# A hybrid decoder layer on eight cores: order of requests at two stage boundaries, a mask on 128 rows, and the order of norm and rotation

### What does this kernel compute?

```python
D_MODEL, BATCH, SEQ = 1024, 16, 2048            # retention 4 heads (dk 128, dv 256, chunk 128)
# NSA: 8 heads in 2 groups, dk 64, blocks of 64, top 8, window 512; D_FF 2816, CONV_W 3
h = rmsnorm(x, norm_mix)
proj = h @ w_in                                  # 1024 x 6424, split into 14 parts
y_a = retention(rq, rk, rv, rg, ret_gn_g) @ w_ret_o
y_b = nsa(nq, kcr, vcr, ksl, vsl, kwn, vwn, ngate, ...) @ w_nsa_o
#   nsa: compressed blocks (mask cmask: block end <= t) + 8 selected blocks + window,
#   each a softmax with the head's slope times distance, mixed by sigmoid gates
x = x + (sigmoid(ga) * y_a + sigmoid(gb) * y_b) @ w_out
a, b = split(rmsnorm(x, norm_ffn) @ w_up)        # 1024 x 5632
x = x + (gelu(conv_b + causal_conv3(a, conv_w)) * b) @ w_down
out = rmsnorm(x, norm_final)
```

### What was edited?

Four parts. In retention, the norm of the next tile goes ahead of the rotation and of the second key projection in the list. At attention's start the window keys and values of sequence 1 are requested first, then the position rows of tile 0, then the mask, which now has 128 rows in memory and is requested for 128 partitions, then the rows of tile 1, the selection keys and values of sequence 1, and the rest; TensorE no longer waits for the zeroing ahead of its first product, and the zeroing counts in two steps. In attention's last tile six more chunks of w_up are requested: 12 and 13 after the last query product, 8 to 11 after the last pair. In the ConvFFN the x rows of tile 1 are requested at the start with those of tile 0, and so ahead of w_up and w_down, and w_up's requests there begin at chunk 14.

```diff
@@ -98,7 +98,8 @@
     c["c_ehot"] = (-30000.0 * (np.arange(32)[:, None] == (t[None, :] // 64))).astype(f).astype(bf)
     tt = (128 * np.arange(16)[:, None] + np.arange(128)[None, :])
     cm = (pc[:, None, None] <= tt[None, :, :]).astype(f)
-    c["c_cmask"] = np.ascontiguousarray(cm.reshape(127, 16 * 128)).astype(bf)
+    c["c_cmask"] = np.zeros((128, 16 * 128), bf)
+    c["c_cmask"][0:127] = cm.reshape(127, 16 * 128).astype(bf)
     kb = np.arange(128)
     c["c_caus"] = (kb[:, None] <= kb[None, :]).astype(f).astype(bf)
     c["c_far"] = (kb[:, None] > kb[None, :]).astype(f).astype(bf)
@@ -324,12 +325,12 @@
             if 1 <= t < NTL - 1:
                 fill += [("sq", t + 1, 0), ("sq", t + 1, 1)]
             fill += [("key", t, 0), ("val", t, 0), ("val", t, 1)]
+            new = project(t + 1) if 1 <= t < NTL - 1 else []
+            if new:
+                fill += [("xn", t + 1, 0), ("xn", t + 1, 1)]
             if t >= 1:
                 fill += [("rot", t - 1, 1)]
             fill += [("key", t, 1)]
-            new = project(t + 1) if 1 <= t < NTL - 1 else []
-            if new:
-                fill += [("xn", t + 1, 0), ("xn", t + 1, 1)]
 
             ya = [("ya", t - 1, cc) for cc in range(4)] if t >= 1 else []
             fill += ya[0:1] + new[0:1] + ya[1:3] + new[1:2] + ya[3:4] + [("ga", t, 0)] + new[2:] + [("ga", t, 1)]
@@ -1041,6 +1042,9 @@
             begin, end = prologue(n + 1) if n + 1 < NTL else [], epilogue(n - 1) if n else []
             if 4 <= n < 8:
                 waiting.append((("ldw", n), "SP", 0.0, []))
+            if n == NTL - 1:
+                waiting.append((("ldn", n), "SP", 0.0, [("q", n, 1, 1)]))
+                waiting.append((("ldk", n), "SP", 0.0, [("A",) + p for p in self.pairs[n]]))
             run(pairs_of(n), begin, end)
         run([], [], epilogue(NTL - 1))
         settle_others(1e9)
@@ -1166,7 +1170,6 @@
                     else:
                         pe.wait_ge(s_gd, gd[ev])
 
-            pe.wait_ge(s_zero, 1)
             for lab in order:
                 kind, n = lab[0], lab[1]
                 b = n % 2
@@ -1310,10 +1313,10 @@
             dve = Lane(eng, s_dve)
             for bb in range(2):
                 for g in range(2):
-                    eng.memset(QTs[bb][g][(64, 0)[g]:(96, 64)[g], :, :], 0.0)
+                    ins = eng.memset(QTs[bb][g][(64, 0)[g]:(96, 64)[g], :, :], 0.0)
+                ins.then_inc(s_zero, 1)
             for k in range(2):
-                ins = eng.memset(SELB[k][:], 0.0)
-            ins.then_inc(s_zero, 1)
+                eng.memset(SELB[k][:], 0.0)
             eng.memset(KWT[1][0][64:96, :], 0.0)
             eng.memset(KST[1][1][32:64, :], 0.0)
             eng.memset(KWT[1][1][0:64, :], 0.0).then_inc(s_kz[1], 1)
@@ -1486,22 +1489,31 @@
                         eng.dma_start(out=QTs[n % 2][g][AROW[g], :, sub * 128:(sub + 1) * 128], in_=qaug[g * 4:(g + 1) * 4, :, c0:c0 + 128]).then_inc(s_qa[n % 2], 16)
 
             halves(hTs[0], self.hT_scr, 0, s_h[0])
-            eng.dma_start(out=cmask[0:127, :], in_=self.cd["c_cmask"]).then_inc(s_c, 16)
+            load_keys(1, 0, KWT, 3)
+            load_keys(1, 1, KWT, 3)
+            load_values(1, VW1, self.vw_scr)
             sp.wait_ge(s_zero, 1)
             positions(0)
+            eng.dma_start(out=cmask[:], in_=self.cd["c_cmask"]).then_inc(s_c, 16)
             for dst, src in ((impB, "c_impB"), (caus, "c_caus"), (far, "c_far")):
                 eng.dma_start(out=dst[:], in_=self.cd[src]).then_inc(s_c, 16)
+            halves(hTs[1], self.hT_scr, 1, s_h[1])
+            sp.wait_ge(s_zero, 2)
+            positions(1)
+            load_keys(1, 0, KST, 2)
+            load_keys(1, 1, KST, 2)
+            load_values(1, VS1, self.vs_scr)
             for s in (1, 0):
-                for g in range(2):
-                    load_keys(s, g, KWT, 3)
-                    load_keys(s, g, KST, 2)
-                load_values(s, VW1, self.vw_scr)
-                load_values(s, VS1, self.vs_scr)
+                if s == 0:
+                    for g in range(2):
+                        load_keys(s, g, KWT, 3)
+                        load_keys(s, g, KST, 2)
+                    load_values(s, VW1, self.vw_scr)
+                    load_values(s, VS1, self.vs_scr)
                 sp.wait_ge(s_kz[s], 1)
                 for g in range(2):
                     for KT in (KWT, KST):
                         eng.dma_start(out=KT[s][g][AROW[g], :], in_=self.cd["c_kaug"]).then_inc(s_ks[s], 16)
-            halves(hTs[1], self.hT_scr, 1, s_h[1])
             eng.dma_start(out=wgb[:].rearrange("p k n -> p (k n)"), in_=self.wgb_scr).then_inc(s_wb, 16)
             eng.dma_start(out=wout[:].rearrange("p k n -> p (k n)"), in_=self.wout_scr).then_inc(s_wb, 16)
             for lab in order:
@@ -1509,6 +1521,14 @@
                 if kind == "ldw":
 
                     for f in (2 * n - 8, 2 * n - 7):
+                        eng.dma_start(out=self.wups[f], in_=self.wup_scr[f]).then_inc(self.s_wf[f], 16)
+                elif kind == "ldn":
+                    sp.wait_ge(s_gen, ge[("q", n, 1)])
+                    for f in (12, 13):
+                        eng.dma_start(out=self.wups[f], in_=self.wup_scr[f]).then_inc(self.s_wf[f], 16)
+                elif kind == "ldk":
+                    sp.wait_ge(s_sc, last_pair[n])
+                    for f in range(8, 12):
                         eng.dma_start(out=self.wups[f], in_=self.wup_scr[f]).then_inc(self.s_wf[f], 16)
                 elif kind == "ldx":
                     sub = lab[2]
@@ -1524,9 +1544,8 @@
                         sp.wait_ge(s_gen, ge[("gb", n - 3, 6)])
                         sp.wait_ge(s_gen, ge[("q", n - 3, 1)])
                     halves(hTs[n % 3], self.hT_scr, n, s_h[n % 3])
-                elif kind == "ldq" and n >= 1:
-                    if n >= 2:
-                        sp.wait_ge(s_sc, last_pair[n - 2])
+                elif kind == "ldq" and n >= 2:
+                    sp.wait_ge(s_sc, last_pair[n - 2])
                     positions(n)
                 elif kind == "woev":
                     sub = lab[2]
@@ -1756,12 +1775,12 @@
 
         def sp_body(eng):
             sp = Lane(eng)
-            for k in range(2):
+            for k in range(4):
                 eng.dma_start(out=xt[k][:], in_=self.x1_scr[k * 128:(k + 1) * 128, :]).then_inc(s_x[k], 16)
             eng.dma_start(out=gff[:], in_=self.g_ffn_row).then_inc(s_g, 16)
             for dst, src in ((cw, self.convw), (cb, self.convb), (gfin, self.g_fin)):
                 eng.dma_start(out=dst[:], in_=src).then_inc(s_c, 16)
-            for fc in range(8, NFC):
+            for fc in range(14, NFC):
                 eng.dma_start(out=wups[fc], in_=self.wup_scr[fc]).then_inc(self.s_wf[fc], 16)
             wd = self.wdn_scr.rearrange("(f p) n -> p f n", p=128)
             for i in range(6):
@@ -1769,7 +1788,7 @@
                 eng.dma_start(out=wdn[:, 4 * i:f1, :], in_=wd[:, 4 * i:f1, :]).then_inc(s_wd[i], 16)
             for lab in order:
                 kind, t = lab[0], lab[1]
-                if kind == "sq" and t >= 1:
+                if kind == "sq" and t >= 2:
                     k = 2 * t + lab[2]
                     sp.wait_ge(s_ob, k - 3)
                     eng.dma_start(out=xt[k % 4][:], in_=self.x1_scr[k * 128:(k + 1) * 128, :]).then_inc(s_x[k % 4], 16)
```

### Where does the old version spend its time?

The page is one execution under the profiler, slowest core; times in us unless marked ns, Lnnn a source line. Parts: engine busy times, 40 slices in busy tenths (PEclk is TensorE's granted clock), DMA queues, the critical chain, the costliest instruction groups (busy, mean ns, idle before and its releaser), DMA issues. The chain is left out here.

```text
span 2612.5 us, 61378 instructions; the slowest of 8 cores (2597.4 to 2612.5 us)
## 1 busy us (share of the span) xinstructions
PE 2410.7 (92%) x21248; PEld 1772.4 (68%) x21248; DVE 1407.9 (54%) x3173; ACT 1356.8 (52%) x3180; POOL 389.6 (15%) x541
## 2 busy tenths in 40 slices
PE   5799999999999389999999998599999999999998
PEld 3576776776777256666666666477777777777776
DVE  1344544544544356576667664366555666666555
ACT  2344444444443176777777775355444555554444
POOL 2111211211100012222223232000000000000000
PEclk9899999999999689999999999799999999999999
DMA  9885685595415523223232312700000011000000
GB/s 166 119 112 94 82 110 97 79 121 88 78 55 142 127 83 91 74 83 115 58 91 58 91 50 82 267 34 33 34 33 33 34 51 48 34 33 34 33 34 34
DMA packets 227727, 203.47 MB, mean 78 GB/s; under 512 B 133697, under 2 KB 195265, under 8 KB 226400
## 3 DMA queue, kind: packets, MB, share of 16 engines
q1 hardware_dynamic: 153616, 161.66, 20.7%
q0 software_dynamic: 73808, 37.87, 14.2%
HBM read 180.70 MB, written 82.35 MB: 101 GB/s over the span
## 5 line engine op out<-in xcount | busy, mean ns | idle before, releaser
L1307 ACT ACTIVATE s_pe<-psf 128x512 bf16<-128x512 f32 x824 | 441.1, 602 | 151.5 <-PE psf L1230 91.7
L1664 PE MATMUL psf<-s_wdn,s_uT 128*128 128x512 bf16 x1408 | 311.4, 379 | 0.0
L1664 PEld LDWEIGHTS psf<-s_wdn,s_uT 128*128 128x128 bf16 x1408 | 136.5, 98 | 155.6
L427 PE MATMUL psf<-s_AR,s_hTA 128*128 128x512 bf16 x1024 | 233.3, 379 | 0.0
L1737 DVE SCALAR_TENSOR_TENSOR s_t<-psf,s_cw,s_t 128x256 f32<-128x256 f32 x352 | 169.6, 482 | 107.1 <-ACT s_t L1695 103.1
L1652 PE MATMUL psf<-s_hTF,s_AR 128*128 128x256 bf16 x1536 | 200.7, 274 | 14.0 <-DVE s_uT L1745 12.7
L1702 ACT ACTIVATE s_ge<-s_t,s_cb 128x256 f32<-128x256 f32 x352 | 178.8, 508 | 55.2 <-DVE s_t L1738 53.2
L1656 PE MATMUL psf<-s_hTF,s_AR 128*128 128x256 bf16 x1536 | 200.5, 274 | 0.0
L1738 DVE SCALAR_TENSOR_TENSOR s_t<-psf,s_cw,s_t 128x256 f32<-128x256 f32 x352 | 170.3, 484 | 38.2 <-DVE s_t L1737 1.8
L1692 ACT COPY psf<-s_halo 128x2 f32<-128x2 f32 x308 | 50.2, 163 | 260.7 <-PE psf L1652 258.4
L1652 PEld LDWEIGHTS psf<-s_hTF,s_AR 128*128 128x128 bf16 x1536 | 150.8, 98 | 35.6 <-issue 14.5
(11 more groups left out here) (177 smaller groups left out, 4565.1 us busy)
## 6 DMA issues: line engine op xcount, KB each, us to landing
s_xt<-x SPq DMA_DIRECT2D x64, 512.0 KB, 5.2
x_scr<-s_xt SPq DMA_DIRECT2D x32, 512.0 KB, 4.4
s_xt<-x_scr SPq DMA_DIRECT2D x32, 512.0 KB, 5.6
out<-s_osb SPq DMA_DIRECT2D x32, 512.0 KB, 3.0
wup_scr<-w_up POOLq DMA_DIRECT2D x16, 704.0 KB, 18.8
hT_scr<-s_hTA SPq DMA_DIRECT2D x16, 512.0 KB, 13.8
ma_scr<-s_maT SPq DMA_DIRECT2D x16, 512.0 KB, 10.6
s_hTB<-hT_scr SPq DMA_DIRECT2D x32, 256.0 KB, 4.0
```

The lines of the kernel that those rows point to most:

```text
L427: ins = eng.matmul(bank[:, :], lhsT=hTs[b][:, kc, cs], rhs=wr[:, kc, col:col + 512], start=(kc == 0), stop=(kc == 7))
L1307: eng.activation(out=pe_[(p - 1) % 7][:], in_=scb[(p - 1) % 3][:, :], func=AF.Exp, scale=0.125).then_inc(s_exp, 1)
L1664: ins = eng.matmul(pd[:, :], lhsT=uT[:, fc, sub * 128:(sub + 1) * 128], rhs=wdn[:, fc, half * 512:(half + 1) * 512], start=(fc == 0), stop ...
```

### What were the times without the change?

| | |
|---|---|
| time, median of 3 runs | 2616.31 us (2615.78 to 2616.43) |
| the profiled execution's own time | 2614.02 us |
| its span, slowest core | 2612.5 us (cores 2597.4 to 2612.5) |
| TensorE matmul busy | 2410.7 us, 92% of the span |
| VectorE, ScalarE, GpSimd busy | 1407.9, 1356.8, 389.6 us |
| retention / attention / ConvFFN | 0 to 861 / 861 to 1641 / 1641 to 2612 us |
| mean granted TensorE clock, this core | 0.972 |
| TensorE busy, 860 to 960 us | 49.1 of 100 us |
| TensorE busy, 1642 to 1700 us | 33.1 of 58 us |

### What happened to the run time?

Faster: a run takes 1.2% less time than it did.

The changed kernel takes 2584.13 us in the profiled execution, against 2614.02 us before. The ratio of after to before is 0.9878 (95% interval 0.9861 to 0.9894), which is 2584.4 us on the 2616.31 us of before: 32 us faster. The forecast was 2563 us, 2547 to 2583.

A forecast was written before the change was run, and what follows sets the result against it. TensorE, busy 92% of the span, was taken as the bound, with gains only where it stands still. Attention's start 29, ConvFFN's start 11 and retention 13 sum to 53 us off 2616: 2563 us, range 2547 to 2583.

The forecast's parts named there:

- The step that failed: retention: Retention: norm ahead of kv ends TensorE's 2.45 us wait per tile, a new 1.4 us rotation wait appears; 13 us won.
- Attention's start: Start of attention: 128-row mask behind the position rows spreads over DMA engines; 29 us won of 34.8 us of waits.
- ConvFFN's start: Start of ConvFFN: tile 1's x rows requested first win 12.7 us, gain row loses about 3; with some clock, 11 us.
- The rival that half came true: Retention's output product waits 4 us or more per tile (20 us lost), starts win only 15: about 2622 us; slower 0.02.

### Why was the forecast wrong?

**What set the outcome.** The kernel is 32 us faster (ratio 0.9878) because attention became 35.3 us shorter and the ConvFFN 10.9 us, and retention 16.3 us longer. With the retention list alone put back, the kernel took 0.9819 of the time before, 2569.0 us: the new list costs 15 us of a gain of 47. The forecast was 53 us faster. By the stages of the profiles, retention came out 29 us worse than forecast and attention 6 us better.

**The step that failed: retention.** The forecast said that the norm ahead of kv saves TensorE's wait of 2.45 us per tile, that the rotation, pushed behind kv, makes a new wait of 1.4 us, and that 1 us per tile is left, 13 us in all. The places of the waits were right and the new wait was mis-sized: it is about 3.2 us in most tiles (45.0 us in 14 waits, where 31.9 us were waited for the norm), and retention became 16.3 us longer. The forecast moved the norm as a block of VectorE work that is ready to run. It didn't ask when the norm's factors are there. ScalarE squares the rows early in the tile, GpSimd makes the factors, and between the two halves GpSimd issues a request of 1.45 us. The profile of before shows all three in the same tile; there GpSimd had started on the second factor 5.4 us before the norm began. Moved forward, it waited 1.25 and 1.22 us for them on VectorE, which runs its list in order, so kv's update started at 423.08 instead of about 421.7 (an estimate: TensorE's product began at 421.04, and before the change the update followed 0.63 us behind it), and the rotation behind it as much later. The test: with only the squares issued earlier, the wait fell to 1.88 us per tile and the time to 0.9755; with the norm taken out of VectorE's way instead, to 1.8 us and 0.9742. The two are equal within their intervals. So about 1.3 us of each 3.2 are the late factors, and 1.9 are the rotation's place behind kv, where 1.4 had been counted. The late factors alone turned the gain into a loss: with them in time, the stretch of retention that was 723.2 us before and 739.6 us with the change took 708.9 us. That gain of 14.3 us lies near the forecast 13 partly by luck, since about 6 us of it are clock, which the forecast of retention didn't count.

**A second omission in the same step: the clock.** The forecast priced a microsecond of wait in retention as a microsecond. From the changed kernel to the one with the list put back, TensorE's waits between 160 us and retention's end fell by 11 us (50.0 to 38.8), and the stretch from tile 0's store by 15.6. From there to the early squares they fell by 8 us (38.8 to 31.1) and the stretch by 15.1. The rest is TensorE's granted clock. The table splits that stretch of retention, on the slowest core; "lost to the clock" is an estimate, TensorE's busy time in steps of 2 us times what the granted clock lacks of 1.00.

| kernel | stretch, us | TensorE not busy | lost to the clock | remainder |
|---|---|---|---|---|
| before | 723.2 | 40.9 | 10.2 | 672.1 |
| the change | 739.6 | 50.8 | 17.5 | 671.3 |
| retention list put back | 724.0 | 42.2 | 11.4 | 670.4 |
| squares early | 708.9 | 34.1 | 4.5 | 670.3 |
| norm behind kv and rotation | 705.1 | 32.6 | 3.2 | 669.3 |
| rotation ahead, norm ahead of kv | 684.5 | 12.0 | 1.7 | 670.8 |

The remainder stays within 3 us, so waits and clock together account for the differences. Of what the change costs in retention, about 10 us are time in which TensorE stood and about 7 are clock.

**Attention's start: right, and 6 us too low.** The forecast was 29 us won of 34.8 us of waits. It read 0.07 DMA share and 27 GB/s as a 127-row mask on one DMA engine of sixteen, with the position rows behind it. Both directions bear it out: the 128-row mask alone, in the old order, gives 0.9935 (17 us); the 127-row mask in the new order takes the kernel from 0.9878 to 0.9936 (15 us back). The Trainium skill, page "DMA: Bandwidth & Descriptors", section "Why a DMA increments its semaphore by 16 and not by 1", names this case: a transfer uses the largest number of engines up to 16 that divides the slowest dimension on both sides, and 127 partitions leave one; the traces agree, with 26 to 27 GB/s at a share of 0.06 to 0.07. Neither part does it alone. Attention takes 780.0 us before, 765.9 with the mask alone, 765.4 with the 127-row mask in the new order and 744.7 with both: 14.1 and 14.6 apart, 35.3 together. With the mask alone TensorE meets the next gate, tile 1's rows (12.4 us); with the order alone the mask and the constants behind it are (18.4 us). The new order came with the dropped wait for the zeroing and the early w_up chunks; no run separates these. The size: in the whole stage TensorE's time not busy fell by 30 us (81 to 51), near the 29. The wait for the zeroing, 5.9 us, became one of 8.0 us for the first rows, which was not in the sum. By the same estimate as for retention, the clock lost 9 us instead of 16, and this gain of 7 us was not in the sum either: in the 60 us that begin 40 us into the stage the granted clock was 0.77 before and 0.97 after.

**ConvFFN's start: right in size, the cause in part argued.** The forecast was 12.7 us won by requesting tile 1's rows first, 3 us lost at the gain row, and 11 us in all. Measured: the wait of 12.7 us is gone, the first wait grew by 3.5 us, the stage is 10.9 us shorter. Before, ScalarE waited 14.4 us for tile 1's x rows, requested at 1681.60 behind w_down, and this wait is gone. But the six w_up chunks requested in attention take 3 MB out of the queue ahead of those rows as well. Neither part was tried alone, so their shares stay open; the profile shows no wait of TensorE for w_up in either kernel.

**The rival that half came true.** The forecast's way to a slower kernel had the output product waiting 4 us or more per tile for the rotation, 20 us lost, and only 15 us won at the starts. It waits about 3.2 us, and retention lost 16. What kept the kernel faster is that the two starts won 46 us instead of the 15 of that scenario.

### What carries over to other kernels?

When an operation is moved forward in an in-order engine, list when each of its inputs is ready, its small factors too, and not only how long it runs: until they arrive it blocks all that stands behind it. In this kernel the squares issued earlier turned 0.9878 into 0.9755, and the same norm ahead of kv with the rotation left in its place gave 0.9667. At a stage's start, fix the gates together: a transfer on one DMA engine of sixteen and the order of the requests behind it were worth 14 us each alone and 35 us together in the stage. Where engines stand still at a DMA share of about a sixteenth, as here at 0.06 to 0.07, look at the partition count of the transfer.

### What did the runs show of the hardware?

- A wait of TensorE of 2.4 us, once per tile of 48 us, can be followed by a lower clock, but most weren't. On the slowest core of the kernel before, 5 of the 13 waits of 2.4 to 2.7 us in retention were followed by it (0.65 to 0.72 in the next 3 us), and 5 of 13 with the list put back. In the changed kernel 9 of 13 waits of 2.9 to 5.2 us were. With the squares early, none of 12 waits of 1.9 us was, but the one of 2.2 us was (0.50). With the norm behind the rotation none of 13 waits of 1.4 to 2.1 us was. The length of the wait alone doesn't decide: with the squares early, a wait of 1.8 us that ended at 812.27 us, at retention's end, was followed by 0.63 and 0.50. Two waits of the kernel before, of 2.39 us that ended at 422.17 and of 2.38 us that ended at 472.15, show both outcomes (the granted clock is the third number from the end):

```profile
422.00:425.00 3.00, 2.83 (x24) 2.33 (x25) 2.56 (x6) 1.39 (x2) 1.99 (x2) 0.74 0.95 72
425.00:428.00 3.00, 3.00 (x21) 2.35 (x20) 0.69 (x1) 0.67 (x1) 0.00 (x0) 0.69 1.25 125
...
472.00:475.00 3.00, 2.85 (x31) 2.63 (x32) 2.64 (x7) 1.41 (x2) 1.97 (x2) 1.00 1.01 72
475.00:478.00 3.00, 3.00 (x34) 2.74 (x32) 1.27 (x2) 1.65 (x3) 0.00 (x0) 1.00 1.35 145
```

  With the squares early, after 1.88 us that ended at 413.34 us:

```profile
414.00:417.00 3.00, 3.00 (x34) 2.74 (x32) 1.49 (x4) 1.03 (x2) 0.00 (x0) 1.00 0.37 95
417.00:420.00 3.00, 3.00 (x34) 2.73 (x32) 1.11 (x2) 1.09 (x2) 0.00 (x0) 1.00 0.10 27
```

  So in retention shortening the waits by 8 to 11 us shortened the stage by some 15, and taking away 28 us of them (38.8 to 11.1) shortened it by 39.5.
- Requests issued behind a transfer that one DMA engine carries are slow to issue too: four position requests took 9.42 us behind the 127-row mask and 2.82 us behind the 128-row one, in the same order. Such a transfer isn't the only thing that does it: in the changed kernel two requests behind 4 MB of weights took 16.28 us, with a DMA share of 1.01. The three lines are of the kernel before, of the mask on 128 rows alone and of the change:

```profile
866.21 9.42 SPq L1486 DMA_DIRECT2D s_QT<-c_qaug  x4
...
865.73 2.82 SPq L1487 DMA_DIRECT2D s_QT<-c_qaug  x4
...
903.81 16.28 SPq L1482 DMA_DIRECT2D s_maTN<-ma_scr  x2
```
